# A hybrid attention and gating layer on eight cores: probabilities scaled by ACT, gate rows evicted by ACT and added by the Pool, gate products at the tenth chunk of a group

## The edit

ACT now multiplies the probabilities of unit i - 1 by the reciprocal of their sum, in four activations, at the head of its step for unit i; DVE keeps the reciprocal, at the head of its step. ACT copies the spread gate row (times 0.5) from PSUM back into `modrow`, and the Pool adds it into `gate_bc`. The short matmuls of a gate row stand behind chunk 9 in all four gate groups (they stood behind chunk 6 in groups 22 and 24, behind chunk 10 in 29 and 32), and ACT's steps of a gate group that lie behind chunk 9 come after the two gate copies in its program, the others ahead of them. Step positions in the gate groups are chunk 9 in group 22, chunks 0 and 11 in group 24, chunk 15 in groups 29 and 32.

```diff
 # gpsimd
+            def gate(t):
+                e.wait_ge(act_gr, t - GT0 + 1)
+                e.wait_ge(d_gb, 16)
+                o = gate_bc[:, sl(t - GT0, 512)]
+                e.tensor_tensor(out=o, in0=o, in1=modrow[:, t % 2], op=ALU.add).then_inc(pool_gt, 1)
...
-            for name in (..., "vs0", "vs1", "g2", "gs0"):
+            for name in (..., "vs0", "vs1"):
                 load(name)
+            gate(GT0)
+            load("g2")
+            gate(GT0 + 1)
+            load("gs0")
             for b in range(NB):
...
                 if b == 2:
                     load("g3")
+                    gate(GT0 + 2)
                 if b == 5:
                     load("gs1")
+                    gate(GT0 + 3)
 # scalar
             def mod_row(t, src):
                 e.wait_ge(pe_ada, t + 1)
                 if t >= 2:
-                    e.wait_ge(*((pe_mt, t - 1) if t < GT0 + 2 else (pe_sel, t - GT0 - 1)))
+                    e.wait_ge(*((pe_mt, t - 1) if t < GT0 + 2 else (pool_gt, t - GT0 - 1)))
                 copy(modrow[:, t % 2], src).then_inc(act_mr, 1)
...
             def exps(i):
+                if 1 <= i <= NU:
+                    e.wait_ge(dve_rd, i)
+                    for k in range(4):
+                        e.activation(out=P[:, (i - 1) % 3, k, 0:128], in_=P[:, (i - 1) % 3, k, 0:128], func=AF.Copy,
+                                     scale=rden[:, (i - 1) % 3, k:k + 1]).then_inc(act_n, 1)
                 if i >= NU:
                     return
                 e.wait_ge(dve_max, i + 1)
...
             for g in range(GA0, OUT0):
+                for k in steps(g, False):
+                    if g not in GATE_AT or STEP_POS[k][1] <= 9:
+                        exps(k)
                 if g in GATE_AT:
-                    mod_row(GATE_AT[g], bank(2 * (1 - pr(g))))
-                for k in steps(g, False):
-                    exps(k)
+                    t = GATE_AT[g]
+                    mod_row(t, bank(2 * (1 - pr(g))))
+                    e.wait_ge(pe_sel, t - GT0 + 1)
+                    copy(modrow[:, t % 2], bank(2 * (1 - pr(g)) + 1), 0.5).then_inc(act_gr, 1)
+                    for k in steps(g, False):
+                        if STEP_POS[k][1] > 9:
+                            exps(k)
 # vector
-            def normalise(i):
+            def invert(i):
                 e.wait_ge(act_e, 4 * i + 4)
+                if i >= 3:
+                    e.wait_ge(act_n, 4 * (i - 2))
                 e.reciprocal(out=rden[:, i % 3], in_=den[:, i % 3]).then_inc(dve_rd, 1)
-                e.wait_ge(dve_rd, i + 1)
-                tt(P[:, i % 3, :, 0:128], P[:, i % 3, :, 0:128],
-                   rden[:, i % 3].unsqueeze(2).broadcast_to([128, 4, 128]), ALU.mult).then_inc(dve_n, 1)
...
             def attend(s):
+                if 0 <= s - 1 < NU:
+                    invert(s - 1)
                 if s < NU:
                     select_max(s)
                 if 0 <= s - 3:
                     gated(s - 3)
                 if 0 <= s - 2 < NU:
                     split(s - 2)
-                if 0 <= s - 1 < NU:
-                    normalise(s - 1)
-
-            def gate_row(g):
-                t = GATE_AT[g]
-                e.wait_ge(pe_sel, t - GT0 + 1)
-                e.wait_ge(d_gb, 16)
-                o = gate_bc[:, sl(t - GT0, 512)]
-                return stt(o, bank(2 * (1 - pr(g)) + 1), 0.5, o, ALU.mult, ALU.add).then_inc(dve_gate, 1)
...
                 for k in steps(g, False):
                     attend(k)
-                if g in GATE_AT:
-                    gate_row(g)
...
             def out_scale(j, i):
-                e.wait_ge(dve_gate, 4)
+                e.wait_ge(pool_gt, 4)
 # tensor
             def turn(i):
-                e.wait_ge(dve_n, i + 1)
+                e.wait_ge(act_n, 4 * i + 4)
...
-                if g in GATE_AT and kc == (6 if g < VS0 else 10):
+                if g in GATE_AT and kc == 9:
                     emptied(e, g - 1)
                     row("g%d" % (GATE_AT[g] - GT0), cact, 2 * (1 - pr(g)))
...
             def begin(g):
                 emptied(e, g - 3 if g < 5 else g - 2)
                 if g - 1 in GATE_AT:
-                    e.wait_ge(dve_gate, GATE_AT[g - 1] - GT0 + 1)
+                    e.wait_ge(act_gr, GATE_AT[g - 1] - GT0 + 1)
```

More of the change, by code:

```diff
@@ L204, in build_nc @@
     pe_S, pe_T, pe_PV, pe_mix, pe_sel, pe_o = sem("pe_scores"), sem("pe_ptrans"), sem("pe_pv"), sem("pe_mix"), sem("pe_gatesel"), sem("pe_out")
+    act_gr = sem("act_gaterow")
     act_su, act_sq, act_ev, act_mr, act_t = sem("act_setup"), sem("act_sq"), sem("act_hT"), sem("act_modrow"), sem("act_tanh")
@@ L209, in build_nc @@
     dve_hs, dve_cb, dve_qc, dve_us = sem("dve_shift"), sem("dve_corrcol"), sem("dve_qcorr"), sem("dve_ugate")
-    dve_bs, dve_ag, dve_ln, dve_gate, dve_mx = sem("dve_bnstats"), sem("dve_bnaggr"), sem("dve_ln"), sem("dve_gate"), sem("dve_mixadd")
-    dve_cp, dve_max, dve_rd, dve_n, dve_pt, dve_at = sem("dve_sel"), sem("dve_max"), sem("dve_rden"), sem("dve_norm"), sem("dve_pt"), sem("dve_attn")
+    dve_bs, dve_ag, dve_ln, pool_gt, dve_mx = sem("dve_bnstats"), sem("dve_bnaggr"), sem("dve_ln"), sem("pool_gate"), sem("dve_mixadd")
+    dve_cp, dve_max, dve_rd, act_n, dve_pt, dve_at = sem("dve_sel"), sem("dve_max"), sem("dve_rden"), sem("act_norm"), sem("dve_pt"), sem("dve_attn")
     dve_m, dve_a, dve_fr, dve_o = sem("dve_outmul"), sem("dve_resid"), sem("dve_fsum"), sem("dve_y")
@@ L361, in _ @@
                                     base=0, channel_multiplier=-1).then_inc(pool_su, 1)
-            for name in ("sc3", "q1", "u0", "u1", "sh0", "sh1", "sh2", "sh3", "kv", "ga0", "ga1", "g0", "g1", "vs0", "vs1", "g2",
-                         "gs0"):
+            def gate(t):
[3 more added lines that the diff above has]
+                e.tensor_tensor(out=o, in0=o, in1=modrow[:, t % 2], op=ALU.add).then_inc(pool_gt, 1)
+            for name in ("sc3", "q1", "u0", "u1", "sh0", "sh1", "sh2", "sh3", "kv", "ga0", "ga1", "g0", "g1", "vs0", "vs1"):
                 load(name)
+            gate(GT0)
+            load("g2")
+            gate(GT0 + 1)
+            load("gs0")
             for b in range(NB):
```

## The program it belongs to

```python
mod = silu(c) @ w_ada[l] + b_ada[l]                 # (B, 3*2048)
shift, scale, gate = split(mod, 3)
h = rms_norm(x, norm_g) * (1 + scale) + shift
z = h @ w_in                                        # 2048 -> 5376
q, k, v, g_attn, u, v_s, g_sgu = split(z, splits)
attn = sliding_window_sink_attention(q, k, v, sinks) * silu(g_attn)
sgu = chunked_spatial_gating(u, v_s, ln_g, ln_b, sgu_w, sgu_b) * silu(g_sgu)
y = concatenate([attn, sgu]) @ w_out
x = rms_norm(x + gate * y, final_g)
# the attention: 16 heads of 64, 2 key/value heads, window 128, with the previous block of keys
probs = softmax(concatenate([masked scores, sink]))[..., :-1]
```

## The kernel as it stood

| | before |
|---|---|
| median of 3 runs | 600.32 us (599.08 to 601.6) |
| the profiled execution's own time | 601.11 us |
| its span on the slowest core (core 1) | 599.5 us |
| spans of the eight cores | 596.3 to 599.5 us |
| granted TensorE clock, median of die 0 and die 1 | 0.953, 0.931 of full speed |
| PE busy, core 1 | 519.1 us (87% of the span) |
| DVE busy | 279.3 us (47%) |
| ACT busy | 141.6 us (24%) |
| POOL busy | 124.2 us (21%) |

### Profiler output for the unedited kernel

How to read it: one execution, slowest core, us unless ns; L and a number is a source line. 1 busy time by engine, 2 the same in 40 slices (tenths; PEclk the granted TensorE clock), 3 DMA queues, 4 the chain that set the end, 5 groups by cost and what they waited for, 6 DMA issues and landing times.

```text
span 599.5 us, 8630 instructions; the slowest of 8 cores (596.3 to 599.5 us)
## 1 busy us (share of the span) xinstructions
PE 519.1 (87%) x2976; PEld 246.2 (41%) x2976; DVE 279.3 (47%) x527; ACT 141.6 (24%) x400; POOL 124.2 (21%) x138
## 2 busy tenths in 40 slices
PE   0435877699999989997989999999996999999993
PEld 0322533344444436642434444444442444444441
DVE  1343311110011143244565767778778666765543
ACT  0556100101010043123332112123233123111121
POOL 5121010100000012000000010120000442677672
PEclk9999578699999989998999999999999899999997
DMA  8999999999969949999992745799661950464313
GB/s 221 222 255 238 158 156 152 159 154 162 158 90 199 136 64 154 163 159 152 164 162 39 110 56 86 86 134 163 87 95 63 189 171 2 163 237 163 140 72 140
DMA packets 61565, 85.02 MB, mean 142 GB/s; under 512 B 1274, under 2 KB 57682, under 8 KB 58196
## 3 DMA queue, kind: packets, MB, share of 16 engines
q0 software_dynamic: 55728, 55.58, 67.4%
q1 hardware_dynamic: 4612, 28.33, 13.3%
q10 hardware_dynamic: 1184, 0.57, 0.5%
HBM read 131.66 MB, written 8.39 MB: 234 GB/s over the span
## 4 chain that ended last, share of the span: by engine, by line
PE 68%; DMA 12%; DVE 8%; issue 5%; ACT 3%; POOL 2%; DVEq 0%; ACTq 0%; POOLq 0%; SPq 0%
PE pp L765 66%; DMA ring<-w_ada 7%; DMA aT<-x 4%; DMA hTa<-ln_g 2%; PE pp L859 1%; DVE pp L632 1%; ACT sb_P L491 1%; DVE tnha L535 1%; DVE aT L532 1%; ACT vn L431 1%; POOL hTa L409 1%; DVE hTa L535 1%; DVE mrow L535 1%; DVE sb_nmax L640 1%; PE pp L786 1%
## 5 line engine op out<-in xcount | busy, mean ns | idle before, releaser
L765 PE MATMUL pp<-hTa,ring 128*128 128x512 bf16 (+1 forms) x816 | 187.9, 388 | 8.7 <-DVE hTa L532 5.8
L765 PEld LDWEIGHTS pp<-hTa,ring 128*128 128x128 bf16 x816 | 78.9, 101 | 109.6 <-issue 28.0
L765 PE MATMUL pp<-ring,aT 128*128 128x512 bf16 x512 | 115.3, 385 | 7.0 <-DVE mrow L535 6.9
L491 ACT ACTIVATE sb_P<-pp,sb_nmax 128x129 bf16<-128x129 f32 x128 | 45.5, 371 | 173.0 <-DVE sb_nmax L640 173.0
L765 PEld LDWEIGHTS pp<-ring,aT 128*128 128x128 bf16 x512 | 49.8, 99 | 67.3 <-issue 11.7
L765 PE MATMUL pp<-ring,hTa 128*128 128x512 bf16 (+1 forms) x400 | 65.7, 322 | 0.0
L409 POOL TENSOR_TENSOR hTa<-hTa 128x512 f32<-128x512 f32 x31 | 50.9, 1660 | 13.8 <-DVE hTa L526 9.6
L765 PEld LDWEIGHTS pp<-ring,hTa 128*128 128x128 bf16 x400 | 32.5, 98 | 31.1 <-issue 3.5
L786 PE MATMUL pp<-sb_ident,aT 128*128 128x128 bf16 x144 | 16.0, 299 | 28.1 <-DVE aT L532 28.1
L520 ACT ACTIVATE cacta<-hTa 128x512 bf16<-128x512 f32 x32 | 20.2, 631 | 69.4 <-POOL hTa L409 66.9
L326 POOL DMA_DIRECT2D ring<-w_ada x10 | 12.1, 1210 | 110.6 <-PE pp L765 110.5
(11 more groups left out here) (117 smaller groups left out, 515.7 us busy)
## 6 DMA issues: line engine op xcount, KB each, us to landing
ring<-w_ada POOLq DMA_DIRECT2D x10, 2048.0 KB, 41.0
ring<-w_in POOLq DMA_DIRECT2D x8, 2048.0 KB, 34.1
aT<-x SPq DMA_DIRECT2D x9, 1024.0 KB, 11.2
ring<-w_out POOLq DMA_DIRECT2D x4, 2048.0 KB, 20.7
hTa<-x SPq DMA_DIRECT2D x8, 1024.0 KB, 5.6
y<-hTa SPq DMA_DIRECT2D x7, 1024.0 KB, 4.1
vn<-w_ada POOLq DMA_DIRECT2D x2, 2048.0 KB, 40.5
aT<-w_in POOLq DMA_DIRECT2D x1, 2048.0 KB, 52.2
```

Of the source, the lines that this page charges most:

```text
L491: e.activation(out=P[:, i % 3, k, 0:129], in_=SC[:, k, 0:129], func=AF.Exp, bias=nmax[:, i % 3, k:k + 1], accum_out=den[:, i % 3, k:k + 1] ...
L765: return e.matmul(out, lhsT=lhs, rhs=rhs, start=start, stop=stop)
```

## A guess before measuring

The prediction took TensorE to bound the kernel where the change acts, with only its few waits to win and DVE mostly off the path. Its terms were summed to minus 3 us, giving 597.3 us, range 594.0 to 600.6.

## Measured

Run time went down by 0.68%.

| | before | after |
|---|---|---|
| median | 599.86 us (12 runs) | 596.33 us (12 runs) |
| ratio, with its 95% interval | | 0.9932 [0.9912, 0.9952] |
| spans of the eight cores in the profiled execution | 596.3 to 599.5 us | 590.7 to 594.8 us |
| PE / DVE / ACT / POOL busy, slowest core | 519.1 / 279.3 / 141.6 / 124.2 us | 517.4 / 255.4 / 184.5 / 128.9 us |

What follows compares the result with a forecast made beforehand.

Steps and rivals of the forecast that it cites:

- Group 24, minus 1.9 us: Gate group 24: TensorE's 1.9 us wait for the gate row's addition on DVE goes, minus 1.9 us.
- The first output group, minus 0.9 us: Group 42: TensorE's 5.3 us wait for the mixing sum, behind the last normalisation on DVE, shrinks by about 0.9 us.
- The waits for the probabilities and the output stage: TensorE's waits for the probabilities (0.8 us) go; in the output stage a lighter DVE may give another 0.5 to 1.
- The four scalings fit under the maximum: ACT's four scalings, at most 371 ns each, fit into DVE's 2.0 us maximum, so the exponentials are not delayed.
- Group 22, the step that was half wrong: Gate group 22: 2.41 us wait becomes about 1.1, 1.0 addition wait vanishes, new 2.6 copy wait; minus 0.9 to plus 1.5.
- Groups 29 and 32, plus 0.5 us: Gate groups 29 and 32: the gate copy comes 0.2 to 0.3 us later in each, plus 0.5 us.
- The sum: Whole kernel: all terms together give minus 3 us, a predicted time of 597.3 us.
- The way to the other side: Late gate groups: scalings delay exponentials and tanh, and group 22 stalls at half clock: 603.5 us; slower was given 0.09.

## Review

### Why the prediction was right, and where it was not

**The main cause.** The change takes 4.1 us off because the few waits of TensorE for DVE shrink or go, not because DVE does 24 us less. The largest part is the addition of the gate row, which no longer stands on DVE ahead of TensorE's next group: between ACT's tanh of group 23 and that of 25 the trace loses 1.89 us, before to after. The output stage loses 0.79 (0.4 of it is a shorter wait for a mixing sum, 1.6 to 1.2 us). The groups around the change from v to its gate, and that gate's eight groups, where waits for the probabilities went, lose 0.45 and 0.29. Group 22 became 1.3 us shorter on the four cores whose clock had fallen there and 0.3 us longer on the other four, 0.5 us shorter in the mean. Against that stand 0.14 us more in the groups of v. Together that is minus 3.8 us, with another minus 0.2 ahead of group 21 whose cause is open, against 4.1 measured.

**Two halves that overlap.** With ACT's scaling alone, the gate rows left on DVE, the kernel is 2.8 us faster (ratio 0.9954); with the gate rows' way through ACT and Pool alone 2.7 us (0.9955). Their sum, 5.5, exceeds the 4.1 of both, though each time is known only to about 1 us either way. The traces agree: from the last eviction of u to the last output multiplication the two take 3.0 and 2.1 us off, both together 3.9. Part of the excess is the wait for the addition, which either half shortens: the scaling by a DVE that comes to it earlier (one of the two waits gone, the other from 1.9 to 1.0 us), the gate rows' way by taking it off DVE. Another part is the clock in the first output group: that stretch became 1.2 us shorter with the scaling alone and 0.03 with both.

**Group 24, minus 1.9 us.** The forecast said that the wait of 1.9 us for the addition goes. This term was right: 21.08 to 19.19 us between the tanh of 23 and that of 25. ACT is free when the spread row is ready, and the copy (0.60 us) is done before chunks 14 and 15 are.

**The first output group, minus 0.9 us.** TensorE's wait for the first mixing sum was predicted to fall from 5.3 to 4.4 us, and did. The time did not follow: the stretch from the tanh of 42 to the first output multiplication went from 10.34 to 10.31 us. In that wait the granted clock fell to half on every core, and on six of eight it stayed low for 6.8 us, in the kernel before as in the one after. On these six it was low for another 3.0 to 4.8 us after the end of the wait before the change, and for 5.7 to 5.8 us after it, so more matmuls ran at half clock. On the two cores where it was low for 3.4 us the stretch fell from 9.9 to 8.9. With the scaling alone all eight were of that kind (9.2 us). What decides between the two lengths is open.

**The waits for the probabilities and the output stage.** The forecast said that 0.8 us of waits for the probabilities (`sb_P`) would go, and they did; the output stage gave 0.8 us where 0.5 to 1 was said. Both come with the scaling alone as well.

**The four scalings fit under the maximum.** The forecast held that ACT's four scalings are over before DVE has the maximum that the exponentials need, and sized them at 371 ns each or less. One takes 390 ns, but they overlap: four take 1.28 us, against 2.0 us of the maximum on DVE. The Trainium skill, on the page "VectorE: DVE Perf Modes" (section "The TRN2 errata — SBUF-src ops pay a fixed extra latency per instruction"), gives 224 cycles plus one per element (without acceleration) at 1.2 GHz for a ScalarE operation within SBUF, an estimate of 293 ns at 128 elements. The trace agrees for the distance from one to the next, (1.28 - 0.39) / 3 = 0.30 us, not for the length of one. Where ACT cannot start them early, in group 24 behind the gate copy, the tanh of 24 comes 1.4 us later after that of 23 (13.17 us in place of 11.74), and no wait of TensorE for it appears.

**Group 22, the step that was half wrong.** The forecast saw a shorter wait ahead of the short matmuls of the gate row, and a new wait for the gate copy, which on ACT stands behind the step of chunk 9. Both sizes were right: the first is 1.12 us (1.1 said), the new one 2.45 (2.6 said). What failed is that the new wait was put beside the one "after which the clock fell". In the kernel before the clock fell after the 2.41 us ahead of the short matmuls, on four cores of eight, and the forecast had this from the one core that was read. After the change it fell in this group on none of the eight, so that the change gave back a fall on half of the cores where a stall at half clock was feared. Windows of 268 to 284 us, cores 1 and 2 of the kernel before (the column PEclk is the mean granted clock):

```profile
core 1: us, PE busy (x) PEld busy (x) DVE busy (x) ACT busy (x) POOL busy (x), PEclk, DMA share, GB/s
268.00:284.00 16.00, 12.59 (x68) 4.87 (x66) 8.48 (x18) 5.60 (x19) 1.14 (x1) 0.89 1.14 152
...
core 2: us, PE busy (x) PEld busy (x) DVE busy (x) ACT busy (x) POOL busy (x), PEclk, DMA share, GB/s
268.00:284.00 16.00, 12.43 (x80) 5.03 (x79) 8.04 (x16) 5.59 (x19) 1.14 (x1) 1.00 1.15 152
```

Core 1 has a mean of 0.89, core 2 keeps 1.00; the first needs 1.5 us more from the tanh of 21 to that of 23 (20.9 against 19.4). After the change the same window shows 1.00 on all eight. That was in part luck, for the new wait can be followed by a fall. With only the gate rows' way changed it has the same length, and on core 4 of eight the clock fell as it ended. With the short matmuls back at their old chunks, core 1 kept the full clock after the 2.4 us ahead of them, and lost it after the 2.45 us for the copy. Core 4 of the first kernel and core 1 of the second, before and after the end of the wait for the copy:

```profile
core 4: us, PE busy (x) PEld busy (x) DVE busy (x) ACT busy (x) POOL busy (x), PEclk, DMA share, GB/s
268.00:274.00 6.00, 3.71 (x35) 1.57 (x36) 3.15 (x9) 1.04 (x6) 1.14 (x1) 1.00 1.15 157
274.00:279.00 5.00, 3.90 (x9) 1.51 (x10) 0.63 (x1) 1.73 (x7) 0.95 (x1) 0.66 1.14 154
...
core 1: us, PE busy (x) PEld busy (x) DVE busy (x) ACT busy (x) POOL busy (x), PEclk, DMA share, GB/s
268.00:277.00 9.00, 5.28 (x42) 2.08 (x42) 3.86 (x8) 3.11 (x12) 1.14 (x1) 1.00 1.14 153
278.00:283.00 5.00, 4.98 (x13) 1.86 (x14) 0.66 (x1) 1.62 (x2) 1.26 (x1) 0.66 1.14 149
```

Putting only the short matmuls back at their old chunks made the kernel 2.0 us slower and brought the 2.4 us wait back, with a fall on six of eight cores, three after the one wait and three after the other. So the moved chunk is worth 1.4 us on a core without a fall, and about 1.5 more where the longer waits would have brought the clock down. The remaining cost of the group is the order on ACT: with the gate copies ahead of the step of chunk 9 the kernel took 593.56 us, ratio 0.9881, 3.1 us faster than the change as made.

**Groups 29 and 32, plus 0.5 us.** The forecast priced a gate copy that comes 0.2 to 0.3 us later in each of the two groups. That cost did not appear: with the gate rows' way alone the stretch of the groups of v is 60.97 us, as before. The 0.14 us that the change did cost there (61.12) come with the scaling alone as well. They lie ahead of the product that spreads the gate row, 0.07 us in each of the two groups; what delays it is open.

**The sum.** It was put at minus 3 us, the change gave minus 4.1. The middles of its own terms (minus 1.9, 0.9, 0.8 and 0.75, plus 0.3 and 0.5) add up to about minus 3.5, so half a microsecond was lost in the adding. Three terms missed. Group 22, plus 0.3 in the middle of what was said, gave minus 0.5, for the clock; groups 29 and 32 cost 0.14 in place of 0.5; and the first output group gave almost nothing of its 0.9. The first two misses and the third go opposite ways, and it is luck that they nearly cancel. The way to the other side, scalings that delay the exponentials in the dense steps of groups 35 to 42, did not occur: those groups became 0.3 us faster.

### What to carry to other kernels

When a kernel's main engine is busy without a break except for a few waits, work taken off a half-idle engine counts only where it stands ahead of one of those waits: here 24 us less on DVE, with the gate rows moved, gave 4.1. Once such a chain goes through another engine, its place in that engine's program order decides: the copy that TensorE waited for stood behind a step that nobody needed yet, and exchanging the two gave 3.1 us more (2.7 of them in that group's stretch of the trace). Read more than one core, and if possible more than one kernel with the same wait, before pricing a fall of the clock or its absence.

### What the runs showed of the hardware

The same wait does not bring the clock down on every core. One profiled execution of each kernel shows this in group 22. With a wait of 2.4 us ahead of the short matmuls, the granted clock fell to half (1.2 GHz) within 1.5 us of its end on 4 of 8 cores in the kernel before, on 6 with ACT's scaling alone, and on 3 with the whole change but the short matmuls at their old chunks. With 1.1 us there, in three kernels, no fall followed before chunk 13 on any of 24 cores. The wait of 2.45 us for the gate copy, which ends six to nine microseconds later, was followed by no fall in the whole change; with the gate rows' way alone the clock fell within the last 0.2 us of it on one core, and with the old chunks 0.6 to 1.2 us after it on three other cores. In the first output group, where TensorE waited 4.4 to 5.7 us, it fell on every core of every kernel, within the wait or at most 0.5 us after it, and stayed low for 3.4 us on some cores and 6.8 on others. A fall of 3.4 us costs 1.5 us of time in group 22.

Activations that follow each other without a wait overlap: one scaling of 128 x 128 elements lasts 0.39 us in the trace, four of them 1.28.
